# Modulation columns, output transposes, last square and output transfers moved in a two-block model kernel

### What does this kernel compute?

```python
# first layer of the first block
f = swiglu(h, ffn_wg, ffn_wu, ffn_wd)            # (silu(h @ wg) * (h @ wu)) @ wd
h = layer_norm(ALPHA * h + f, ln2_g, ln2_b)
# second block
mod = silu(c) @ w_mod + b_mod                    # 3072 values = 24 columns of 128
shift, scale, gate = split(mod, 3)
h = rms_norm(x, g_norm) * (1 + scale) + shift
...
x = x + gate * (merged @ w_o)
return rms_norm(x, g_final)
```

### What was edited?

Twelve modulation columns are made in three groups of four behind the fourth, fifth and sixth of the last eight down tiles; of the other twelve, seven stay ahead of the norm's sums, five behind its last spread, and none between. The transposes of the first final slab come one tile later, together with those of the second. VectorE adds the square of slab k-1 ahead of the update of slab k, and the eighth square is not added there: TensorE sums the seven-square total first and then the eighth square into the same four PSUM columns. The three last transposes of the first three token tiles come behind those sums and are signalled by themselves. The output goes in four transfers of 512 KB instead of eight of 256 KB.

```diff
--- before.py
+++ after.py
@@ -762,11 +762,10 @@
                     sp.dma_start(posi[:, :], a["positions_2"].broadcast_to((P, S))).then_inc(b2_landed, 16)
 
             for t in range(ST):
-                for b, ready in enumerate((y_left, y_right)):
-                    sp.wait_ge(ready, t + 1)
-                    sp.dma_start(out[0, t * P:(t + 1) * P, b * S:(b + 1) * S], y_tok[:, t, b * S:(b + 1) * S]) \
-                      .then_inc(y_out, 16)
-            sp.wait_ge(y_out, 16 * 2 * ST)
+                sp.wait_ge(y_left, t + 1)
+                sp.wait_ge(y_right, t + 1)
+                sp.dma_start(out[0, t * P:(t + 1) * P, :], y_tok[:, t, :]).then_inc(y_out, 16)
+            sp.wait_ge(y_out, 16 * ST)
 
 
         @block.gpsimd
@@ -1217,6 +1216,8 @@
                         tile(e * N_PART + n, UH, UL, kt=PT, use=(n, e * (N_PART // RING) + n // RING), ready=u_ready)
                         if last and j == 2:
                             norm_shift(2, BASE_MIX[1] - KT)
+                        if last and 3 <= j < 6:
+                            mod_columns(4 * (j - 3), 4 * (j - 2))
 
                 with pe.Fori(0, DENSE_PARTS - 1) as e:
                     down(e)
@@ -1224,8 +1225,7 @@
                         n = n0 + N_PART + j
                         tile(e * N_PART + n, HH, HL, use=(n, e * (N_PART // RING) + n // RING))
                 down(DENSE_PARTS - 1, last=True)
-                norm_statistics(2, (lambda: mod_columns(0, 7), lambda: mod_columns(7, 11),
-                                    lambda: mod_columns(11, N_MOD)))
+                norm_statistics(2, (lambda: mod_columns(12, 19), None, lambda: mod_columns(19, N_MOD)))
 
             def router():
 
@@ -1527,10 +1527,10 @@
             for k in range(1, KT):
                 if k >= 2:
                     tile(B2_O + k, GH, GL)
-                if k >= 1:
-                    pe.wait_ge(hg_ready, k)
+                for j in (0, 1) if k == 2 else (k - 1,) if k >= 3 else ():
+                    pe.wait_ge(hg_ready, j + 1)
                     for t in range(2):
-                        final_turn(t, k - 1, 3 + 2 * t + (k - 1) // 4)
+                        final_turn(t, j, 3 + 2 * t + j // 4)
             taken(pe, B2_O + KT - 3)
             for k in range(4):
                 final_turn(2, k, late[0])
@@ -1539,16 +1539,19 @@
             taken(pe, B2_O + KT - 2)
             for k in range(4, KT - 1):
                 final_turn(2, k, late[1])
+            taken(pe, B2_O + KT - 1)
+            pe.wait_ge(fsq_used, KT - 2)
+            for t in range(ST):
+                pe.matmul(bank[late[2]][:, t:t + 1], rstd[:, t * P:(t + 1) * P], mean_w[:, 0:1], start=(t == 0), stop=False)
+            pe.wait_ge(lsq_ready, 5 * KT)
+            for t in range(ST):
+                last = pe.matmul(bank[late[2]][:, t:t + 1], sq[:, (KT - 1) % 2, t * P:(t + 1) * P], mean_w[:, 0:1],
+                                 start=False, stop=(t == ST - 1))
+            last.then_inc(fsum_done, 1)
             pe.wait_ge(hg_ready, KT)
             for t in range(2):
                 final_turn(t, KT - 1, 4 + 2 * t)
-            final_turn(2, KT - 1, late[1])
-            taken(pe, B2_O + KT - 1)
-            pe.wait_ge(fsq_used, KT - 1)
-            for t in range(ST):
-                last = pe.matmul(bank[late[2]][:, t:t + 1], rstd[:, t * P:(t + 1) * P], mean_w[:, 0:1], start=True,
-                                 stop=True)
-            last.then_inc(fsum_done, 1)
+            final_turn(2, KT - 1, late[1]).then_inc(fsum_done, 1)
             pe.wait_ge(lstd_ready, 5)
             for k in range(4, KT):
                 last = final_turn(3, k, late[2])
@@ -2114,6 +2117,7 @@
             act.activation(fsd[:, :], bank[(B2_O + KT - 1) % RING][:, 0:ST], ACT.Sqrt, bias=eps[:, 1:2]) \
                .then_inc(lstd_ready, 1)
             act.wait_ge(frs_ready, 1)
+            act.wait_ge(fsum_done, 2)
             late = [(B2_O + j) % RING for j in (5, 6, 7)]
             for t, b in enumerate((3, 5, late[0], 7)):
                 act.activation(y_tok[:, t, 0:S], bank[b][:, :], ACT.Identity, scale=fsd[:, t:t + 1]) \
@@ -2930,20 +2934,18 @@
 
             for k in range(KT):
                 n = B2_O + k
+                if k >= 2:
+                    squared(k - 1)
                 dve.wait_ge(tile_done, n + 1)
                 take(dve.scalar_tensor_tensor(out=H[:, k, :], in0=bank[n % RING][:, :],
                                               scalar=mod[:, 2 * KT + k:2 * KT + k + 1], in1=H[:, k, :],
                                               op0=ALU.mult, op1=ALU.add), n)
-                if k >= 2:
-                    squared(k - 1)
-            squared(KT - 1)
             dve.wait_ge(lstd_ready, 5)
             dve.reciprocal(fsd[:, :], fsd[:, :]).then_inc(frs_ready, 1)
             dve.wait_ge(frs_ready, 1)
             late = [(B2_O + j) % RING for j in (5, 6, 7)]
             for t, b in enumerate((4, 6, late[1], late[2])):
-                if t == ST - 1:
-                    dve.wait_ge(fsum_done, 2)
+                dve.wait_ge(fsum_done, 3 if t == ST - 1 else 2)
                 dve.tensor_scalar(y_tok[:, t, S:2 * S], bank[b][:, :], fsd[:, t:t + 1], None, ALU.mult) \
                    .then_inc(y_right, 1)
```

### What did one profiled run look like?

How to read it: one execution, slowest core, us unless ns; L and a number is a source line. 1 busy time by engine, 2 the same in 40 slices (tenths; PEclk the granted TensorE clock), 3 DMA queues, 4 the chain that set the end, 5 groups by cost and what they waited for, 6 DMA issues and landing times.

```text
span 2383.7 us, 30540 instructions
## 1 busy us (share of the span) xinstructions
PE 2306.4 (97%) x11035; PEld 1833.9 (77%) x11035; DVE 1458.0 (61%) x2166; ACT 1183.4 (50%) x1621; POOL 552.8 (23%) x230
## 2 busy tenths in 40 slices
PE   7999999999999999999999999999979999999998
PEld 5766777788787667688888888888857788888786
DVE  5367674611162576678889888888887562244332
ACT  4244342222332344377787777777754742333333
POOL 4212323544422211210000000000022344423342
PEclk9999999999989999999999999999998999999999
DMA  8211238823333111379999999999961233322231
GB/s 228 54 45 45 73 105 246 274 80 95 108 113 90 51 46 44 136 301 356 375 389 389 373 369 386 387 384 362 376 242 58 80 99 97 88 71 71 63 97 62
DMA packets 321672, 435.51 MB, mean 183 GB/s; under 512 B 15088, under 2 KB 259232, under 8 KB 321568
## 3 DMA queue, kind: packets, MB, share of 16 engines
q1 hardware_dynamic: 301932, 402.58, 48.5%
q10 hardware_dynamic: 17332, 23.17, 3.1%
q0 software_dynamic: 2304, 8.39, 0.9%
HBM read 409.97 MB, written 22.02 MB: 181 GB/s over the span
## 4 chain that ended last, share of the span: by engine, by line
PE 86%; DVE 6%; DMA 4%; ACT 2%; issue 1%; SPq 0%; ACTq 0%; DVEq 0%
PE bank L838 20%; PE bank L1275 19%; PE bank L842 10%; PE bank L1286 9%; PE bank L1454 6%; PE bank L1151 5%; DMA mod_raw<-in_w_mod_dram 2%; PE bank L1126 2%; PE bank L1187 2%; PE bank L1168 2%; DVE mod_sum L2237 1%; PE bank L1294 1%; PE bank L1034 1%; PE bank L879 1%; PE bank L883 1%
## 5 line engine op out<-in xcount | busy, mean ns | idle before, releaser
L778 POOL TENSOR_TENSOR rest<-raw,head 128x1024 fp32r<-128x1024 f32 (+1 forms) x210 | 530.0, 2529 | 1055.3 <-ACT head L1581 1023.5
L2525 DVE TENSOR_TENSOR rest_m<-raw_m,head_m 128x1408 fp32r<-128x1408 f32 (+1 forms) x405 | 576.1, 1456 | 84.5 <-ACT head_m L1651 80.0
L1651 ACT ACTIVATE head_m<-raw_m 128x1408 fp32r<-128x1408 f32 (+1 forms) x405 | 495.1, 1251 | 106.4 <-DMA raw_m<-in_moe_wu_dram 37.4
L1581 ACT ACTIVATE head<-raw 128x1024 fp32r<-128x1024 f32 (+1 forms) x210 | 226.0, 1077 | 259.6 <-PE bank L842 181.7
L838 PE MATMUL bank<-HH,head 128*128 128x512 f32 x760 | 308.4, 406 | 10.6 <-DVE Q L2301 5.6
L838 PE MATMUL bank<-HL,head 128*128 128x512 f32 x760 | 301.9, 397 | 0.0
L1275 PE MATMUL bank<-head_m,XH 128*128 128x512 f32 x720 | 277.1, 385 | 2.3 <-DVE rest_m L2525 1.6
L1275 PE MATMUL bank<-head_m,XL 128*128 128x512 f32 x720 | 270.4, 375 | 0.0
L1275 PE MATMUL bank<-rest_m,XH 128*128 128x512 f32 x720 | 270.3, 375 | 0.0
L842 PE MATMUL bank<-HH,rest 128*128 128x512 f32 x760 | 192.7, 395 | 0.0
L838 PEld LDWEIGHTS bank<-HH,head 128*128 128x128 f32 x760 | 143.8, 189 | 51.9 <-issue 13.6
(11 more groups left out here) (457 smaller groups left out, 3860.7 us busy)
## 6 DMA issues: line engine op xcount, KB each, us to landing
raw_m<-in_moe_wg_dram SPq DMA_DIRECT2D x120, 704.0 KB, 8.1
raw_m<-in_moe_wu_dram SPq DMA_DIRECT2D x120, 704.0 KB, 7.1
raw_m<-in_moe_wd_dram SPq DMA_DIRECT2D x165, 512.0 KB, 5.0
raw<-in_w_in_dram SPq DMA_DIRECT2D x110, 512.0 KB, 4.0
raw<-in_w_o_dram SPq DMA_DIRECT2D x24, 512.0 KB, 4.0
mod_raw<-in_w_mod_dram ACTq DMA_DIRECT2D x12, 1024.0 KB, 6.5
raw<-in_ffn_wg_dram SPq DMA_DIRECT2D x22, 512.0 KB, 3.8
raw<-in_ffn_wu_dram SPq DMA_DIRECT2D x22, 512.0 KB, 3.9
```

Source lines behind the costliest of these rows:

```text
L778: pool.tensor_tensor(rest[slot][:, 0:kt, :], raw[slot][:, 0:kt, :], head[slot][:, 0:kt, :], ALU.subtract).then_inc(weights_split, 1)
L1581: act.activation(head[slot][:, 0:kt, :], raw[slot][:, 0:kt, :], ACT.Copy).then_inc(head_done, 1)
L1651: act.activation(head_m[at_ % HEADS_M][:, 0:w], raw_m[at_ % RAWS][:, 0:w], ACT.Copy) \
L2525: dve.tensor_tensor(rest_m[at_ % RAWS][:, 0:w], raw_m[at_ % RAWS][:, 0:w], head_m[at_ % HEADS_M][:, 0:w], ALU.subtract).then_inc(gran_spli ...
```

### How fast was the old version?

| | us |
|---|---|
| time, median of 3 runs | 2378.3 (2377.86 to 2378.34) |
| profiled execution, its time | 2385.51 |
| profiled execution, span | 2383.7 |
| TensorE busy | 2306.4 (97%) |
| VectorE busy | 1458.0 (61%) |
| ScalarE busy | 1183.4 (50%) |
| GpSimd busy | 552.8 (23%) |

### What did the forecast say?

The prediction took the kernel to be bound, where changed, by TensorE and short engine chains in which it idles or runs at half clock. Terms 2.0 + 4.1 + 1.5 = 7.6 us, less a little, gave 2371.2 us, range 2368.0 to 2375.5.

### Did it help?

Change in run time: -0.30%.

The changed kernel takes 2373.35 us (median of 9 runs, 2370.73 to 2376.06) against 2379.84 us for the kernel before (9 runs, 2377.86 to 2385.42). The ratio of the two is 0.9970 with a 95% interval of 0.9960 to 0.9981, so by the ratio 7.1 us less, between 4.5 and 9.5 us (the two medians are 6.5 us apart).

The account below looks back on a forecast made before the run.

Parts of the forecast that it names:

- the norm: Dense norm: twelve modulation columns leave the half-clock gap for the down tiles; gain 4.8 us, cost 2.8, net 2.0 us.
- the end: After the eighth tile: no wait for VectorE's 0.61 us sum, three transposes leave the root's front; about 1.5 us saved.
- the final tiles: Final output tiles: no 2.1 us TensorE idle or slow matmuls behind it; 8.0 us become 3.95, 4.1 us saved.
- The output transfers: Output transfers: same bytes, starting when both halves of a tile are ready, as before; zero change.
- The danger named: Down tiles: one-column bunches might halve the clock for 20 us, costing about 10 us, for a time of 2381 us.

### Why was the prediction right?

The forecast was 2371.2 us against 2378.3, a gain of 7.1 us out of 7.6 us summed; measured were 7.1 us (4.5 to 9.5), and a time of 2373.35 us within the forecast range of 2368.0 to 2375.5. The total was met; the terms behind it were met in part. That the two gains agree to the tenth is luck: the norm gave more than forecast, the end less, and the final tiles give the forecast amount only in some executions.

**The main cause.** TensorE was held up in two places, and both were opened. At the end of the program it idled 2.1 us for the first scaled slab before two transposes; with those transposes alone put one tile later the kernel took 5.2 us less (2.9 to 7.9). With all the changes at the end and none at the norm it took 5.7 us less (1.9 to 9.5). The rest comes from the dense norm, where 24 one-column products for the modulation no longer stand on TensorE's path between the statistics and the next projection; with these alone moved it took 1.7 us less (3.8 less to 0.5 more). The two halves add up to 7.4 us, and the pieces read from the traces below to between 7.4 and 8.9 us.

**The norm: gain forecast 4.8 us, cost 2.8 us, net 2.0 us.** In the traces the stretch from the first statistics product to the end of the first two projection tiles went from 30.4 to 24.2 us, a gain of 6.2, at a cost of 2.6 us in the down tiles: net 3.6. The cost was sized right. The gain was too small by 1.4 us, and the parts show where. The norm's last product ended 2.2 us sooner, where the forecast had 1.4: in this execution the clock fell one step later, so that the second group of statistics took 1.09 us instead of 1.51, and it came back during the last products, which took 1.75 us instead of 2.05. The products behind it gave 3.4 us, as forecast, but in this trace by another route: the ten that were left ran at full clock in 1.17 us, and TensorE then idled 0.78 us until ScalarE had the head of the first slab. The first two projection tiles themselves, which the forecast left unchanged, took 0.5 us less, since the full clock came back sooner after their start. With the columns moved alone, in an execution in which the clock stayed low for 10 us without a break, the same three parts were 1.6, 3.4 and 0.9 us: 5.9 together. So the gain is that of products taken away, and only a small part of it hangs on when the clock moves.

That it is their number was tested: with the eight products between the norm's steps moved behind them, the stretch stayed at 30.4 us. That it reaches the end was tested too: 32 more such products in the gap lengthened the stretch by 5.2 us and the run by 9.8 us (6.4 to 12.9). How much the norm's part is worth in run time is less sure: the 1.7 us of the columns moved alone has an interval that holds the 3.3 us net of its trace but doesn't prove it.

**The final tiles: forecast 4.1 us.** In the pair of traces the stretch from the end of the first two output tiles to the end of the eighth went from 39.0 us to 34.9, which is 4.1. But the forecast took it for certain that the clock falls behind the idle. Four of the profiled executions have that idle: that of the kernel before, and those of three kernels that were edited near the norm and whose end was left as it was. The first 16 matmuls behind it took 5.27, 5.27, 4.99 and, at a granted clock of 1.00 throughout, 3.73 us. In the last of these the stretch took 37.5 us. So the move is worth 2.6 us (37.5 less 34.9) where the clock doesn't fall, and 4.1 us where it does. The three profiled executions without the idle kept the full clock there; that the idle is what lets the clock fall is likely from this, three of four against none of three, but not proven. The Trainium skill, TensorE: Matmul & The Clock Gate, in Part 1 on the HAM clock gate, calls the gate run-variable, as it looks at activity on a schedule of its own and not on that of the kernel. The four executions agree with that: the same instructions, two outcomes.

**The end: forecast 1.5 us.** It was 1.1 us (4.78 to 3.65 us from the eighth tile to the first scaled output), and this is the term that was sized too large. The sums now begin 1.42 us behind the tile instead of 3.38, but they take 0.79 and 0.91 us instead of 0.80: 2.0 us gained and 0.9 lost. Two things weren't in the forecast. In the chain of before the eighth square waited for one addition of 0.61 us on VectorE, that of the seventh square; its own addition wasn't in the chain, as it ran beside ScalarE's scaling and ended before the three transposes did. And TensorE has 13 transposes queued behind the eighth tile (1.42 us), which in the kernel before ran while it would have waited anyway; now the sums wait for them. The chain has only TensorE there: the eighth square was ready 1.5 us behind the tile, 0.7 us before its sum began.

**The output transfers: forecast zero.** From the first scaled output to the end 7.98 us became 7.85 us with four transfers of 512 KB instead of eight of 256 KB. Transfers alone weren't run.

**The danger named** was that the groups of one-column products let the clock fall in the down tiles. It didn't happen: the first 16 matmuls behind a group ran at the same 0.23 us apart as elsewhere, with 0.1 us per group lost at the seam.

### What carries over to other kernels?

Small products put into a norm's gap weren't free here: where they run on behind the last step that the next tiles need, each costs its time at the lower clock (0.21 us here), while between dense tiles it costs 0.11 us with the seam, so put in the gap only as many as fit before the next work is ready. Where TensorE goes to transpose or sum what two other engines have just begun, put a whole tile in between; the idle is the sure part of the gain (2.6 us here), and a clock that falls behind it the part that comes in some executions (1.5 us more). Before a chain between engines is shortened, look for work that ran in its waits: it moves onto the path, as the 13 transposes did. When executions of one kernel differ by more than the change is worth, compare stretches with each other, and not spans.

### What did the runs show of the hardware?

- Float32 products of one moving column ran at half clock although TensorE was busy all the time: with 50 of them in one piece (700.6 to 711.1 us, in the kernel with 32 more of them in the gap) it was busy 1.00 of each microsecond, and the granted clock was 0.50 throughout. Between the down tiles, eight at a time (0.79 us), such products left the clock at 1.00.
- The clock's fall isn't tied to one instruction: behind the same modulation and statistics products it came from 0.8 to 3.2 us after the first statistics product in seven traces.
- One kernel, the one before, took from 2371.0 to 2386.2 us in 17 runs of one session: twice the effect of the change. The three shortest had a mean granted clock of 0.985 or 0.986, the three longest of 0.980 to 0.983. In the traces differences arise in stretches that no edit touched: up to the first statistics product the five kernels with all their modulation columns in the norm's gap took from 688.8 to 695.8 us.
